# A two-layer trunk with experts taken in pairs, the first loads reordered, the last dense chunk moved, and buffers realigned

## The diff under test

Four things change together. (1) Experts are taken in pairs: one gather of 32 matmuls moves 256 one-hot columns for both experts, in banks 6 and 7 and then 4 and 5; `ex_hi` and `ex_lo` hold both. Unit order at the turn from the even to the odd expert changes: the odd expert's first gate and up units stand before the even one's last down units. The transposes of the last hidden chunk are followed by half the gather before the wait for `exT_lo`, half after. SiLU writes in place of `ex_act`, `exT` takes the place of `norm_w`, and the final norm weight is loaded at the end. (2) The first loads come in the order tile 0 of x, identity, norm weight, tile 1 of x; the remaining constants come later. Unit 0 is split before tile 0's transposes are copied out, tile 1's transposes come after the first half of the products, and dummy matmuls (`keep_warm`) are put in. (3) In the dense stage the last chunk's up units come before the last but one chunk's down units, and the last chunk's transposed hidden values have tiles of their own. (4) `place` puts every buffer of 512 bytes or more at 128 past a multiple of 512 and others at a multiple of 32; before, all were at a multiple of 32.

```diff
-        at = [(nc.sbuf_base + 31) // 32 * 32]
+        at = [nc.sbuf_base]
+
+        def aligned(size=512):
+            line, phase = (512, 128) if size >= 512 else (32, 0)
+            at[0] += (phase - at[0]) % line
+            return at[0]
 
         def place(name, shape, dt):
             size = int(np.prod(shape[1:])) * (2 if dt == BF16 else 4)
-            t = nc.alloc_sbuf_tensor_at(name, shape, dt, offset=at[0])
-            at[0] += (size + 31) // 32 * 32
+            t = nc.alloc_sbuf_tensor_at(name, shape, dt, offset=aligned(size))
+            at[0] += size
             return t
 
         raw = place("raw", [P, RAW, UNIT], F32)
...
-        msk = place("msk", [P, 3 * P], BF16)
-        zeros = place("zeros", [P, 512], BF16)
-        norm_w = place("norm_w", [P, D], F32)
         chan = place("chan", [P, 40], F32)
         stat = place("stat", [P, 64], F32)
         spare = place("spare", [P, 9], F32)
         router = place("router", [P, KT, NEXP], F32)
+        msk = place("msk", [P, 3 * P], BF16)
+        zeros = place("zeros", [P, 512], BF16)
+        norm_w_at = aligned()
+        norm_w = place("norm_w", [P, D], F32)
         rt = place("rt", [P, KT, 2 * NEXP], F32R)
-        region = at[0]
+        region = aligned()
...
+        last_hi = place("last_hi", [P, 4, SEQ], F32R)
+        last_lo = place("last_lo", [P, 4, SEQ], F32R)
...
+        ex_act = place("ex_act", [P, 512], F32)
...
-        ex_hi = place("ex_hi", [P, KT, P], F32R)
-        ex_lo = place("ex_lo", [P, KT, P], F32R)
-        ex_act = place("ex_act", [P, 512], F32)
-        ex_sil = place("ex_sil", [P, 512], F32)
+        final_w = nc.alloc_sbuf_tensor_at("final_w", [P, D], F32, offset=region)
+        ex_hi = place("ex_hi", [P, KT, 2 * P], F32R)
+        ex_lo = place("ex_lo", [P, KT, 2 * P], F32R)
+        assert at[0] <= after_xT, at[0]
+        at[0] = norm_w_at
         exT_hi = place("exT_hi", [P, 4, P], F32R)
         exT_lo = place("exT_lo", [P, 4, P], F32R)
-        assert at[0] <= after_xT, at[0]
+        assert at[0] <= norm_w_at + D * 4, at[0]
         at[0] = wide_at
         ey_hi = place("ey_hi", [P, D], F32R)
         ey_lo = place("ey_lo", [P, D], F32R)
         assert at[0] <= cst_at, at[0]
         at[0] = cst_at + CONST_AT["cos"][0] * 4
-        put_in = place("put_in", [P, 2, P], F32R)
+        put_in = place("put_in", [P, 2, 2 * P], F32R)
...
-            for t in range(2):
-                sp.dma_start(res[:, t, :], x[0, t * P:(t + 1) * P, :]).then_inc(x_in[t], 16)
-            sp.dma_start(cst[:], consts).then_inc(consts_in, 16)
+            sp.dma_start(res[:, 0, :], x[0, 0:P, :]).then_inc(x_in[0], 16)
+            sp.dma_start(cst[:, 0:P], consts[:, 0:P]).then_inc(ident_in, 16)
+            sp.dma_start(norm_w[:], mix_norm_w[0:1, :].partition_broadcast(P)).then_inc(norm_w_in, 16)
+            sp.dma_start(res[:, 1, :], x[0, P:2 * P, :]).then_inc(x_in[1], 16)
...
+                        sp.dma_start(cst[:, P:], consts[:, P:]).then_inc(consts_in, 16)
...
+                if q == 0:
+                    keep_warm(10)
                 turn_normed(q, 0)
                 if q:
                     pe.wait_ge(res_added, 2 * q)
                 else:
-                    turn_normed(q, 1)
+                    keep_warm(8)
                 pe.wait_ge(xT_lo_ready, 4 * q + 2)
                 half_products(0, 0)
-                if q:
-                    turn_normed(q, 1)
+                turn_normed(q, 1)
                 half_products(1, 0)
...
+                up_then_gate(DENSE0 + 32, 0, FCH - 2)
                 for h in range(2):
-                    wide_unit(DENSE0 + 38 + h, xT_hi, xT_lo, 4 * h, [2, 3])
+                    wide_unit(DENSE0 + 36 + h, xT_hi, xT_lo, 4 * h, [2, 3])
+                deep_unit(DENSE0 + 38, dnT_hi, dnT_lo, 0, SUMS, False, False)
                 turn(FCH)
+                deep_unit(DENSE0 + 39, dnT_hi, dnT_lo, 2, SUMS, False, False)
                 pe.wait_ge(dnT_hi_ready, FCH)
                 pe.wait_ge(dnT_lo_ready, FCH)
-                deep_pair(DENSE0 + 40, dnT_hi, dnT_lo, 0, SUMS)
+                deep_pair(DENSE0 + 40, last_hi, last_lo, 0, SUMS)
...
+            def gather(half):
+
+                for k in range(4):
+                    o = ps[:, (6, 4)[half] + k // 2, (k % 2) * SEQ:(k % 2) * SEQ + SEQ]
+                    d = slice((4 * half + k) * P, (4 * half + k + 1) * P)
                     for t in range(2):
-                        mm(o, tok_hi[:, t, k * P:k * P + P], put_in[:, t, :], start=(t == 0), stop=False)
-                        last = mm(o, tok_lo[:, t, k * P:k * P + P], put_in[:, t, :], start=False, stop=(t == 1))
-                    if k % 4 == 3:
-                        last.then_inc(gathered_ps, 1)
+                        mm(o, tok_hi[:, t, d], put_in[:, t, :], start=(t == 0), stop=False)
+                        last = mm(o, tok_lo[:, t, d], put_in[:, t, :], start=False, stop=(t == 1))
+                last.then_inc(gathered_ps, 1)
...
+                pe.wait_ge(put_in_ready, done // 2 + 1)
+                for half in range(2):
+                    gather(half)
                 for h in range(2):
-                    pe.wait_ge(ex_lo_ready, 2 * done + h + 1)
-                    wide_unit(base + h, ex_hi, ex_lo, 4 * h, [0])
-
-                def expert(e, last_one):
-                    r = e * FCH
+                    pe.wait_ge(ex_lo_ready, done + h + 1)
+                    ex_unit(base + h, 0, 4 * h, 0)
...
+                    def back_of(odd):
+                        pe.wait_ge(ey_lo_ready, e + odd + 1)
+                        pe.wait_ge(put_back_ready, e + odd + 1)
+                        for t in range(2):
+                            for half in range(2):
+                                o, cols = ps[:, 4 + 2 * t + half, :], slice(half * 512, half * 512 + 512)
+                                mm(o, put_back[:, t * P:t * P + P], ey_hi[:, cols], start=True, stop=False)
+                                last = mm(o, put_back[:, t * P:t * P + P], ey_lo[:, cols], start=False, stop=True)
+                            last.then_inc(back_ps, 1)
+
+                    def step(j, odd, n, v):
+
+                        pe.wait_ge(ex_silu, n)
                         for h in range(2):
-                            wide_unit(base + 4 + h, ex_hi, ex_lo, 4 * h, [0], v)
-                        turn(f + i + 1)
+                            ex_unit(j + h, odd, 4 * h, 0, v)
+                        turn(n)
                         for h in range(2):
-                            wide_unit(base + 6 + h, ex_hi, ex_lo, 4 * h, [1], v)
-                        pe.wait_ge(exT_lo_ready, f + i + 1)
+                            ex_unit(j + 2 + h, odd, 4 * h, 1, v)
+                        pe.wait_ge(exT_lo_ready, n)
+                        down(j + 4, v, False)
+
+                    for h in range(2):
+                        ex_unit(base + 2 + h, 0, 4 * h, 1, r)
+                    pe.wait_ge(res_added, e * 2 + 6)
+                    put_back_of(0)
+                    pe.wait_ge(routed, 1)
+                    open_sums([2, 3])
+                    with pe.Fori(0, FCH - 1) as i:
+                        step(base + 4, 0, f + i + 1, r + i)
+
+                    j = base + 4 + (FCH - 1) * RAW
+                    pe.wait_ge(ex_silu, f + FCH)
+                    for h in range(2):
+                        ex_unit(j + h, 1, 4 * h, 0, r)
+                    turn(f + FCH)
+                    for h in range(2):
+                        ex_unit(j + 2 + h, 1, 4 * h, 1, r)
+                    pe.wait_ge(exT_lo_ready, f + FCH)
+                    down(j + 4, r, True)
+
+                    j += RAW
+                    pe.wait_ge(ex_silu, f + (FCH + 1))
+                    ex_unit(j, 1, 0, 0, r)
+                    back_of(0)
+                    ex_unit(j + 1, 1, 4, 0, r)
+                    pe.wait_ge(res_added, e * 2 + 8)
+                    turn(f + (FCH + 1))
+                    put_back_of(1)
+                    open_sums([2, 3])
+                    for h in range(2):
+                        ex_unit(j + 2 + h, 1, 4 * h, 1, r)
+                    pe.wait_ge(exT_lo_ready, f + (FCH + 1))
+                    down(j + 4, r, False)
+
+                    with pe.Fori(0, FCH - 2) as i:
+                        step(j + RAW, 1, f + i + (FCH + 2), r + i)
+                    turn(f + 2 * FCH)
+                    if not last_one:
+                        pe.wait_ge(put_in_ready, p + (done // 2 + 2))
+                        gather(0)
+                    pe.wait_ge(exT_lo_ready, f + 2 * FCH)
+                    if not last_one:
+                        pe.wait_ge(put_back_ready, e + 2)
+                        pe.wait_ge(slot_w_ready, e + 2)
+                        gather(1)
+                    down(base + PAIR_UNITS - 2, r, True)
+                    if not last_one:
                         for h in range(2):
```

(194 more changed lines are left out.)

245 lines of the change are left out of this document (122 added, 123 removed).

## What the kernel has to compute

```python
h = rmsnorm(x, mix_norm_w[layer])                      # x: 256 tokens x 1024, float32, 2 layers
x = x + hybrid_mixer(h, ...)                           # in-projection to 7680 columns, attention,
                                                       # short convolution, retention, out-projection
h = rmsnorm(x, ffn_norm_w[layer])
# layer 0
x = x + swiglu(h, w_gate, w_up, w_down)                # dense, D_FF = 3584
# layer 1
x = x + moe_swiglu(h, w_router, w_gate, w_up, w_down)  # 8 experts, 2 per token
# at the end
out = rmsnorm(x, final_norm_w)

def swiglu(h, w_gate, w_up, w_down):
    return (jax.nn.silu(h @ w_gate) * (h @ w_up)) @ w_down

def moe_swiglu(h, w_router, w_gate, w_up, w_down):
    logits = (h @ w_router).astype(jnp.float32)
    top_v, top_i = lax.top_k(logits, TOP_K)            # TOP_K = 2
    top_p = jax.nn.softmax(top_v, axis=-1)
    combine = jnp.sum(jax.nn.one_hot(top_i, N_EXPERTS) * top_p[..., None], axis=-2)
    out = jnp.zeros_like(h)
    for e in range(N_EXPERTS):                         # each D_FF_EXPERT = 3584
        out = out + combine[..., e:e + 1] * swiglu(h, w_gate[e], w_up[e], w_down[e])
    return out
```

## The kernel as it stood

| what | value |
|---|---|
| time, median of 3 runs | 1789.67 us (1784.88 to 1792.03) |
| time of the profiled execution | 1790.89 us |
| its span | 1789.0 us |
| TensorE (PE) busy | 1752.9 us, 98% |
| VectorE (DVE) busy | 1355.8 us, 76% |
| ScalarE (ACT) busy | 1112.5 us, 62% |
| mean granted TensorE clock | 0.991 |
| DMA | 486.70 MB, mean 272 GB/s |
| chain that ended last | PE 97%, DVE 1%, ACT 1% |
| stretch 1090 to 1770 us (experts) | PE 678.59, DVE 608.24, ACT 509.17 us busy of 680, 339 GB/s |

### Its profile

How to read it: one execution, slowest core, us unless ns; L and a number is a source line. 1 busy time by engine, 2 the same in 40 slices (tenths; PEclk the granted TensorE clock), 3 DMA queues, 4 the chain that set the end, 5 groups by cost and what they waited for, 6 DMA issues and landing times.

```text
span 1789.0 us, 24584 instructions
## 1 busy us (share of the span) xinstructions
PE 1752.9 (98%) x8439; PEld 1461.1 (82%) x8439; DVE 1355.8 (76%) x1404; ACT 1112.5 (62%) x1278; POOL 4.6 (0%) x11
## 2 busy tenths in 40 slices
PE   7999999999989999999999999999999999999996
PEld 6898878888778988878888888888888888888885
DVE  7665565544467755679888899899898889898986
ACT  4644445444346444457777777777777777777774
POOL 0000000000000000000000000000000000000000
PEclk9999999999999999989999999999999999999998
DMA  9544546556535445849989989999999999899980
GB/s 352 178 152 143 207 153 206 190 173 201 190 129 182 154 164 187 305 155 365 380 319 376 368 326 372 347 353 371 337 359 371 328 377 373 318 374 352 340 328 25
DMA packets 207192, 486.70 MB, mean 272 GB/s; under 512 B 8572, under 2 KB 8740, under 8 KB 207140
## 3 DMA queue, kind: packets, MB, share of 16 engines
q1 hardware_dynamic: 206420, 483.41, 75.9%
q10 hardware_dynamic: 720, 2.62, 0.4%
HBM read 484.96 MB, written 1.05 MB: 272 GB/s over the span
## 4 chain that ended last, share of the span: by engine, by line
PE 97%; DVE 1%; ACT 1%; issue 0%; DMA 0%; DVEq 0%
PE ps L525 28%; PE ps L530 28%; PE ps L526 28%; PE ps L596 3%; PE ps L579 1%; PE ps L588 1%; PE ps L581 1%; PE ps L909 1%; PE ps L908 1%; PE ps L970 0%; PE ps L971 0%; DVE wide L1319 0%; PE ps L601 0%; DVE w_lo L396 0%; DMA res<-in_x_dram 0%
## 5 line engine op out<-in xcount | busy, mean ns | idle before, releaser
L396 DVE TENSOR_TENSOR w_lo<-raw,w_hi 128x1024 fp32r<-128x1024 f32 x580 | 678.5, 1221 | 196.8 <-ACT w_hi L389 195.0
L389 ACT ACTIVATE w_hi<-raw 128x1024 fp32r<-128x1024 f32 x580 | 578.6, 1055 | 261.6 <-PE ps L530 255.3
L396 DVE TENSOR_TENSOR w_lo<-deep,w_hi 128x1024 fp32r<-128x1024 f32 x336 | 391.5, 1221 | 48.1 <-ACT w_hi L389 48.0
L389 ACT ACTIVATE w_hi<-deep 128x1024 fp32r<-128x1024 f32 x336 | 334.4, 1055 | 81.3 <-PE ps L530 81.1
L525 PE MATMUL ps<-w_hi,ex_hi 128*128 128x512 f32 x896 | 356.2, 398 | 0.0
L526 PE MATMUL ps<-w_hi,ex_lo 128*128 128x512 f32 x896 | 350.1, 391 | 0.0
L530 PE MATMUL ps<-w_lo,ex_hi 128*128 128x512 f32 x896 | 277.0, 390 | 0.0
L525 PE MATMUL ps<-w_hi,xT_hi 128*128 128x512 f32 x672 | 265.1, 394 | 4.2 <-issue 4.1
L526 PE MATMUL ps<-w_hi,xT_lo 128*128 128x512 f32 x672 | 262.5, 391 | 0.0
L530 PEld LDWEIGHTS ps<-w_lo,ex_hi 128*128 128x128 f32 x896 | 168.8, 188 | 36.1
L525 PEld LDWEIGHTS ps<-w_hi,ex_hi 128*128 128x128 f32 x896 | 168.9, 189 | 34.5
(11 more groups left out here) (221 smaller groups left out, 1515.1 us busy)
## 6 DMA issues: line engine op xcount, KB each, us to landing
raw<-in_w_in_dram SPq DMA_DIRECT2D x60, 1024.0 KB, 5.2
deep<-in_moe_w_gate_dram SPq DMA_DIRECT2D x56, 1024.0 KB, 6.9
deep<-in_moe_w_up_dram SPq DMA_DIRECT2D x56, 1024.0 KB, 7.5
raw<-in_moe_w_up_dram SPq DMA_DIRECT2D x56, 1024.0 KB, 7.3
raw<-in_moe_w_down_dram SPq DMA_DIRECT2D x56, 1024.0 KB, 6.2
raw<-in_moe_w_gate_dram SPq DMA_DIRECT2D x56, 1024.0 KB, 7.2
deep<-in_moe_w_down_dram SPq DMA_DIRECT2D x56, 1024.0 KB, 6.3
raw<-in_dense_w_gate_dram SPq DMA_DIRECT2D x14, 1024.0 KB, 5.1
```

The source lines that it names most:

```text
L389: nc.scalar.activation(w_hi[:, j % SPLIT, part], unit[:, part], ACT.Copy).then_inc(hi_ready, 1)
L396: nc.vector.tensor_tensor(w_lo[:, j % SPLIT, part], source(j)[0][:, part], w_hi[:, j % SPLIT, part].bitcast(F32), ALU.subtract).then_inc(l ...
```

## On the chip

Change in run time: -0.93%.

The kernel after takes 1773.6 us (1772.33 to 1773.87, 4 runs), beside 1790.45 us for the one before (1784.88 to 1792.03, 4 runs): the ratio is 0.9907, 95% interval [0.9891, 0.9923], or 16.9 us less by the medians. The profiled execution took 1773.87 us, its span is 1772.0 us, its mean granted clock 0.995. Against the shorter executions of the kernel before, the gain is some 12 us: of 20 later ones, 8 took 1784.8 to 1786.0 us at a mean granted clock of 0.994 to 0.995, and 12 took 1789.5 to 1792.1 us at 0.991 to 0.993, as the traced one did.

A forecast was written before the change was run, and what follows sets the result against it. TensorE, busy 98% of the span, was taken to bound the kernel. Gathers 13.6, dense end 4 and start 3.5, less 2.5 for new waits, gave 18.6 us less: 1771 us, range 1764 to 1779.

The forecast's parts named there:

- half the gather matmuls: Expert gathers: 32 matmuls of 256 columns take 3.8 us a pair instead of 7.2; four pairs save 13.6 us.
- the start: Kernel start: splitting unit 0 first and delaying tile 1's transposes moves first products from 18.77 to near 15.3, saving 3.5 us.
- the dense end: End of dense stage: a down product before each of two TensorE waits, 1.3 and 2.5 us, saves 4 us.
- new waits at the pair borders: Expert stage: larger PSUM copies and less work covering the hidden chunk's transposes and output rounding cost 2.5 us.
- The rival: Expert stage: VectorE, about 90% busy, falls behind at pair borders, transfers too; ends at 1795 us; chance of slower 0.02.
- Placement: Buffer addresses: put at nothing, since only small tiles and those behind uT move.

## Review

### Why the prediction was right, and where it was not

**The main cause, as forecast: half the gather matmuls.** The change gathers two experts' tokens in one stream of 256 one-hot columns. The forecast was 3.6 us an expert before, 3.8 us a pair after, 13.6 us saved in four pairs. In the traces a pair took 248.1 us before and 244.8 after, three times in a row, and the kernel's last part, which had one gather more before, got 3.5 us shorter: 13.4 us in all, of the 17.0 between the traces. With the 256-column gather matmuls cut into 128-column ones and nothing else changed, the pair took 248.2 us again, and the kernel 1791.87 us, no faster than the 1790.45 before. This shows the 3.4 us a pair. The 1791.87 us hold more than that: the first gather, twice as many matmuls and at granted clock 0.50, took 13.3 us in place of 6.0, and in two of ten executions, at a higher mean clock, the kernel took 1783.6 us.

**Why 256 columns cost what 128 did.** Gather matmuls of 128 columns started 0.113 us apart and of 256 columns 0.12 apart, each with its own load of a stationary tile; the router's, which move 8 or 16 columns, start 0.112 apart. The moving columns don't set this rate; that the load does is inferred. The forecast had the first two figures from the trace before, the second from other matmuls of the same width.

**What it had wrong: the start.** The forecast read a wait at 18.77 us, in the chain of work that ended last, as the start of the first products, and wanted to move it to 15.3: 3.5 us saved. The first product had started at 14.13, and that wait was 0.32 us long. The change starts it at 17.52, because unit 0's load lands only at 12.8 us, and then ScalarE splits it, and VectorE does unit 0's two rests (2.36 us) and after them the transposes' (1.21 us), for which the first product waits. The first products then run 0.43 us apart in place of 0.23. The loss is 4.8 us by the trace. With the whole start put back alone, the kernel takes 1770.02 us against 1773.6. With only the first loads put back it takes 1774.31 and its first product starts at 17.02, so the order of the loads is not the cause. What is left is the order of work on the engines, with the dummy matmuls; these were not taken out alone, but in the kernel after they end 2.67 us before the first product and don't hold it up. With only the order of ScalarE and VectorE put back the first product comes at 14.84, and tile 1's transposes, which TensorE still does behind the first products, hold up unit 1's split instead: the channel rows' transposes come at 42.63 us, against 41.92. That this kernel took 1771.82 us goes with a higher clock at the entry to the experts, where it needed 21.1 us for what took 23.8.

**Undersized: the dense end.** At the end of the dense stage TensorE waited twice, 1.3 and 2.5 us, and the forecast was that a down product before each wait saves 4 us. It measured 5.8 us in the trace and 6.3 us when the old order was put back alone (1779.87 us). The term left out is what follows the waits: TensorE's products ran at the lower of its two levels (1.2 GHz, 0.43 us apart instead of 0.23) for some 8 of the matmuls behind the 2.5 us wait. The Trainium skill, "TensorE: Matmul & The Clock Gate", section "Wait — 56ns, not 53.3ns?", gives 426.7 ns for 512 columns at the lower level; the 0.43 us of the trace agrees.

**Oversized: new waits at the pair borders.** 2.5 us were set aside for new waits, from larger copies out of PSUM and less work to cover them. After, TensorE has no wait between 800 and 1740 us. At the first gather it waits 0.4 us for the rounded tokens and 1.1 us, against 0.7 before, for the one-hot columns. The rival, that VectorE would fall behind and end the kernel at 1795 us, did not come about: from 1090 to 1755 us VectorE was busy 600.65 of 665 us, and TensorE 663.20.

**Left out: the entry to the experts and the tail.** Before, the first expert's products ran at granted clock 0.50 from 780 to 785 us, after at 1.00; that is 2.3 us. The last four matmuls of the last put-back ran 0.43 us apart before and 0.23 after, most of the 0.76 us at the end. With the 1.6 us behind the dense end's wait the clock gave 4.6 us, and it took some 1.6 back at the start, whose first products ran at the lower level after and not before. The forecast had no term for any of it. Only one execution of the kernel before was traced, and how much of this another would show stays open.

**Placement, rightly put at nothing.** With every buffer at the next multiple of 32 the kernel took 1772.86 us against 1773.6, and a pair 244.8 to 244.9 us against 244.8. The large rings and the split tiles already lay 128 past a multiple of 512.

**The sum.** Forecast: 18.6 us less, or 1771 us. Measured by the spans: gathers 13.4, dense end 5.8, start -4.8, entry 2.3, tail 0.8 and small shifts in the mixers and the routing -0.4, together 17.0 us. The gathers were right in mechanism and size. That the total came so close is luck: the missed sign at the start, 8.3 us, was largely offset by a dense end that gave 1.8 us more, by clock gains of 3.0 us that had no term, and by 2.5 us of waits that did not come.

### What to carry to other kernels

Where every matmul loads its own stationary tile, look at the time from start to start against the moving columns: where 128 and 256 columns cost nearly the same (here 0.113 and 0.12 us), gather or transform two groups at once. Before moving work to the front of a kernel, find the first product in the timeline, not in the chain, and move the orders of all engines together. A wait on TensorE can cost more than its length, by the matmuls behind it that run at the lower clock (here 1.6 us behind one of 2.5). Where the clock in single stretches moves the time by microseconds, a change is weighed by segments of the traces and not by the medians alone.

### What the runs showed that was not expected

- In both kernels whose first gather used 128 columns (before, and the one with the gather cut), the first expert products ran at the lower clock level. In all six others, with 256 columns, they ran at the full one, also where the clock had been low ahead of the gather. What decides it wasn't isolated.
- Behind a wait of 2.06 us at the start of the dense stage, the same in both kernels, the products fell to the lower clock before (0.43 us apart from 264.4 us on) and not after (0.23 from 268.4 on). It cost nothing there, as the kernel after waits 1.5 us for VectorE right behind.
- Dummy matmuls did not keep the clock up for the first products of the kernel after: 10 of them ran from 1.36 us and 8 from 12.03 us, then came a wait of 2.67 us, and the products ran 0.43 us apart. With the order of ScalarE and VectorE put back no wait came between, and from 15.97 us on they ran 0.23 us apart.
- Matmuls of 128 and of 256 columns in the first gather were both 0.21 us apart at the lower level.
- The same new start put the transposes of the channel rows anywhere from 40.41 to 42.33 us in four kernels, and unit 0's split started anywhere from 11.2 to 12.8 us; the old start gave 37.13 and 37.38.
